# GpSimd takes the gate multiply and the shift add of three norms

**Trace summary.** The page is one execution under the profiler, slowest core; times in us unless marked ns, Lnnn a source line. Parts: engine busy times, 40 slices in busy tenths (PEclk is TensorE's granted clock), DMA queues, the critical chain, the costliest instruction groups (busy, mean ns, idle before and its releaser), DMA issues. The chain is left out here.

```text
span 3373.1 us, 42285 instructions
## 1 busy us (share of the span) xinstructions
PE 2734.3 (81%) x16276; PEld 1611.9 (48%) x16276; DVE 1040.3 (31%) x2048; ACT 735.8 (22%) x1436; POOL 428.1 (13%) x568
## 2 busy tenths in 40 slices
PE   6886975878888885696886999994688985999993
PEld 5685763653333334474653433431576773333331
DVE  3534337431111114527434111112522644111113
ACT  3412234221000003314512000001311742000001
POOL 0132000101111111000100111112000510111111
PEclk9897986889999997797997999997799997999997
DMA  4002438469999985321238999996301118999995
GB/s 128 11 10 102 139 109 288 179 249 411 407 408 410 415 343 206 120 93 28 76 121 360 403 410 413 415 412 260 99 25 45 30 60 342 404 414 415 416 421 207
DMA packets 218279, 826.99 MB, mean 245 GB/s; under 512 B 60267, under 2 KB 85099, under 8 KB 138204
## 3 DMA queue, kind: packets, MB, share of 16 engines
q1 hardware_dynamic: 186300, 722.27, 54.7%
q0 software_dynamic: 31776, 101.96, 8.2%
HBM read 784.29 MB, written 67.08 MB: 252 GB/s over the span
## 5 line engine op out<-in xcount | busy, mean ns | idle before, releaser
L2405 PE MATMUL f1e_psum_up<-f_raw,f1e_xT 128*64 128x512 f32 x712 | 212.1, 654 | 42.0 <-DMA f_raw<-in_w_up_dram 33.4
L2405 PE MATMUL f3e_psum_up<-f_raw,f3e_xT 128*64 128x512 f32 x640 | 155.1, 608 | 13.1 <-DMA f_raw<-in_moe_w_dram 13.1
L254 PE MATMUL l_psum_acc<-l_w_hi,m_hT_hi 128*128 128x512 f32 x288 | 116.6, 405 | 29.7 <-DVE l_w_lo L248 29.7
L2405 PEld LDWEIGHTS f1e_psum_up<-f_raw,f1e_xT 128*64 128x64 f32 x712 | 61.1, 148 | 135.4 <-issue 132.6
L255 PE MATMUL l_psum_acc<-l_w_lo,m_hT_hi 128*128 128x512 f32 x288 | 114.1, 396 | 0.0
L256 PE MATMUL l_psum_acc<-l_w_hi,m_hT_lo 128*128 128x512 f32 x288 | 114.1, 396 | 0.0
L2405 PE MATMUL f2e_psum_up<-f_raw,f2e_xT 128*64 128x512 f32 x432 | 102.9, 608 | 8.5 <-DMA f_raw<-in_moe_w_dram 8.5
L2260 POOL DMA_INDIRECT f_xin<-hbuf,g_src x98 | 93.8, 957 | 124.1 <-DVE g_src L2145 72.1
L2494 ACT ACTIVATE f2e_xT<-f2e_psum_xT 128x512 f32<-128x512 f32 (+1 forms) x33 | 22.3, 675 | 362.1 <-PE f2e_psum_xT L2373 362.1
L2494 ACT ACTIVATE f3e_xT<-f3e_psum_xT 128x512 f32<-128x512 f32 (+1 forms) x33 | 21.4, 649 | 335.5 <-PE f3e_psum_xT L2373 335.5
L248 DVE TENSOR_TENSOR l_w_lo<-l_raw,l_w_hi 128x512 fp32r<-128x512 f32 x70 | 47.9, 691 | 134.2 <-ACT l_w_hi L243 134.1
(11 more groups left out here) (887 smaller groups left out, 6094.3 us busy)
## 6 DMA issues: line engine op xcount, KB each, us to landing
f_raw<-in_moe_w_dram SPq DMA_DIRECT2D x209, 1024.0 KB, 28.1
c_y<-in_moe_w_dram SPq DMA_DIRECT2D x64, 1024.0 KB, 27.5
f_raw<-in_w_gate_dram SPq DMA_DIRECT2D x45, 1024.0 KB, 28.7
f_raw<-in_w_up_dram SPq DMA_DIRECT2D x44, 1024.0 KB, 29.3
f_raw<-in_w_down_dram SPq DMA_DIRECT2D x43, 1024.0 KB, 29.5
c_rows<-in_moe_w_dram SPq DMA_DIRECT2D x41, 1024.0 KB, 28.5
f2e_raw<-in_moe_w_dram SPq DMA_DIRECT2D x40, 1024.0 KB, 28.2
f3e_raw<-in_moe_w_dram SPq DMA_DIRECT2D x30, 1024.0 KB, 27.8
```

The source lines that it names most:

```text
L254: pe.matmul(out, lh, rh, start=first, stop=False)
L2405: mm = pe.matmul(out[lo:lo + HALF, :], x[:, kk * HALF:(kk + 1) * HALF], w[z][:, k * FF:(k + 1) * FF], start=(kk == 0), stop=(kk == KD - 1))
```

**Old kernel.**

| | before |
|---|---|
| time, median of 3 runs | 3377.19 us (3376.76 to 3380.34) |
| the profiled execution, its own time | 3374.9 us |
| its span in the trace | 3373.1 us |
| TensorE busy | 2734.3 us (81%) |
| VectorE busy | 1040.3 us (31%) |
| ScalarE busy | 735.8 us (22%) |
| GpSimd busy | 428.1 us (13%) |
| phase `np`: first ScalarE work to last split | 1281.67 to 1305.27 us |
| phase `ne`: first ScalarE work to last split | 1388.36 to 1418.18 us |
| phase `no`: first ScalarE work to last split | 2345.24 to 2393.70 us |
| phase `nf`: first ScalarE work to last scaling | 3347.98 to 3370.02 us |

**Task.**

```python
def rmsnorm(x, g):
    xf = x.astype(jnp.float32)
    y = xf * lax.rsqrt(jnp.mean(xf * xf, axis=-1, keepdims=True) + EPS)
    return (y * g.astype(jnp.float32)).astype(x.dtype)

def modulate(h, shift, scale):
    return h * (1 + scale) + shift
```

**Change tried.** In every norm phase that has a gate or a shift, GpSimd now does those two operations; VectorE's combine is cut in two (`vector`, then `added`), and `added(t)` is placed later in VectorE's order. GpSimd's next gather (`refill`) stands behind the gate multiply of tile t+2 and the shift add of tile t.

```diff
-        if mix:
+        shifted = [t for t in range(n) if SH[which[t]] is not None]
+        if mix or shifted:
             @block.gpsimd
             def _(pool):
-                mix.pool(pool)
+                if mix:
+                    mix.gated(pool, 0)
+                    mix.gated(pool, 1)
+                for t in range(n):
+                    if mix and t + 2 < n:
+                        mix.gated(pool, t + 2)
+                    if t in shifted:
+                        pool.wait_ge(scaled, shifted.index(t) + 1)
+                        pool.tensor_tensor(H[:, t, :], H[:, t, :], SH[which[t]][:, :], ALU.add).then_inc(h_done, 1)
+                    if mix:
+                        mix.refill(pool, t)
...
             if mix:
                 mix.vector(v, link, 0)
                 mix.vector(v, link, 1)
+                mix.added(v, 0)
             mean(0)
             for t in range(n):
                 i = which[t]
                 if mix and t + 2 < n:
                     mix.vector(v, link, t + 2)
+                if mix and t + 1 < n:
+                    mix.added(v, t + 1)
                 if t + 1 < n:
                     mean(t + 1)
...
-                if SH[i] is not None:
-                    link(ins)
-                    ins = v.tensor_tensor(H[:, t, :], H[:, t, :], SH[i][:, :], ALU.add)
-                ins.then_inc(h_done, 1)
+                ins.then_inc(scaled if SH[i] is not None else h_done, 1)
...
-    def pool(self, pool):
-        for t in range(self.DEEP, len(self.xs)):
-            pool.wait_ge(self.used, t - self.DEEP + 1)
-            self.gather(pool, t)
+    def refill(self, pool, t):
+
+        if t + self.DEEP < len(self.xs):
+            pool.wait_ge(self.used, t + 1)
+            self.gather(pool, t + self.DEEP)
+
+    def gated(self, pool, t):
+        if self.rows:
+            i = [k for k, r in enumerate(self.rows) if r is self.gates[t]][0]
+            if t == 0:
+                pool.wait_ge(self.g_in, 16 * len(self.rows))
+            pool.wait_ge(self.both, t + 1)
+            acc = self.first[t % 2]
+            pool.tensor_tensor(acc[:, :], acc[:, :], self.G[i], ALU.mult).then_inc(self.gate_done, 1)
...
-        link(v.scalar_tensor_tensor(out=acc[:, :], in0=self.Y[t % self.DEEP][1], scalar=self.R.wts[:, 1, t:t + 1],
-                                    in1=acc[:, :], op0=ALU.mult, op1=ALU.add))
+        v.scalar_tensor_tensor(out=acc[:, :], in0=self.Y[t % self.DEEP][1], scalar=self.R.wts[:, 1, t:t + 1],
+                               in1=acc[:, :], op0=ALU.mult, op1=ALU.add).then_inc(self.both, 1)
+
+    def added(self, v, t):
+        acc = self.first[t % 2]
+        v.wait_ge(self.both, t + 1)
         if self.rows:
-            i = [k for k, r in enumerate(self.rows) if r is self.gates[t]][0]
-            if t == 0:
-                v.wait_ge(self.g_in, 16 * len(self.rows))
-            link(v.tensor_tensor(acc[:, :], acc[:, :], self.G[i], ALU.mult))
+            v.wait_ge(self.gate_done, t + 1)
         v.tensor_tensor(self.xs[t], self.xs[t], acc[:, :], ALU.add).then_inc(self.used, 1)
```

More of the change, by code:

```diff
@@ L287, in norm_phase @@
         pt = [s.ps(f"pt{i}", 2) for i in range(2)]
-        ssq_done, ms_done, root_done, h_done = (s.sem(k) for k in ("ssq", "ms", "root", "h"))
+        ssq_done, ms_done, root_done, h_done, scaled = (s.sem(k) for k in ("ssq", "ms", "root", "h", "scaled"))
         t_done, evac_a, evac_v, v_own = (s.sem(k) for k in ("t", "eva", "evv", "vown"))
@@ L2626, in place @@
         self.first = [s.sb(f"first{i}", [P, D]) for i in range(2)]
-        self.first_done, self.used = s.sem("first"), s.sem("used")
+        self.first_done, self.used, self.both, self.gate_done = (s.sem(k) for k in ("first", "used", "both", "gated"))
     def load_rows(self, sp):
```

**Forecast.** VectorE, nearly always busy, was taken to bound the norm phases. Losses of 23 us in no, 8 in nf, 3 in np and 1 in ne made 35: 3377.2 + 35 = 3412 us; predicted 3411, between 3396 and 3425.

**After the run.** Change in run time: +1.6%.

The change made the kernel slower: 3429.99 us (median of 4 runs, 3428.59 to 3439.44) against 3378.77 us (median of 4 runs, 3376.76 to 3381.06). The ratio is 1.0158, with a 95% interval of 1.0143 to 1.0173, so 51.2 us by the medians.

The account below looks back on a forecast made before the run.

Parts of the forecast that it names:

- the gather held behind GpSimd's arithmetic: In no and nf, gathers go out later, behind GpSimd's gate multiply and, in no, shift add; phases end 23 and 8 us later.
- the square sums that VectorE's new order exposes: Square sum now straight behind each add: about 3 us in np with the later add, part of 8 us in nf.
- 3 us with the later add: In np, which gains nothing, the later add and exposed square sums together cost about 3 us.
- GpSimd's arithmetic relieves VectorE: Ten gate multiplies and twelve shift adds of 1.22 us leave VectorE in the norm phases, at most 27 us.
- counted on from the first combine: In no: gates 0 and 1 done at 2353, shift 0 at 2362, tile 3's combine at 2369 instead of 2360.42.
- forecast +23: Phase no ends about 23 us later: tile 3's combine comes late, then tiles 4 and 5 each wait a round.
- the terms that the forecast named for a round: For tiles 4 and 5 in no: combine, add, square sum, scaling, shift 2.5, gather 2.6, landing 5, some 14 us a tile.
- forecast +8: In nf the gather moves from 3353.32 to about 3360.7, its combine from 3361.91 to 3367; the end moves by 8 us.
- forecast +1: In ne GpSimd keeps pace, and the longer tail costs 1 us.
- The opposite case: Gathers land before VectorE wants them despite later issue, its relief mostly shows, about 3360 us; faster was given 4%.

**Why the prediction was right in direction and too small.**

The forecast was 3411 us (its sum, 3377.2 + 35, gives 3412), with a range of 3396 to 3425 and 90% for slower; 3430.0 us were measured. It had the direction and two of the mechanisms, the gather held behind GpSimd's arithmetic and the square sums that VectorE's new order exposes. It lacked a third, that GpSimd's arithmetic and VectorE's operations hold each other up, and the size came out too low: +35 us forecast, +51 measured. The loss lies in four norm phases: np (four tiles, combine only) went from 23.6 to 28.8 us, ne (six tiles, shift only) from 29.8 to 31.8, no (six tiles, combine, gate and shift) from 48.5 to 77.8, and nf (the last, four tiles, combine and gate) from 22.0 to 35.4.

**The main cause.** About half of the loss is the place of the gather in GpSimd's order. With the gather of tile t+3 put ahead of GpSimd's gate multiply and shift add, and all else as in the changed kernel, the time was 3403.7 us, 26.3 less than 3430.0; the phases no and nf alone account for 24.6 of it. In the changed kernel the gather of tile 3 went out 19.9 us into no and not 5.3, and the three late gathers then went out 14.6 and 15.0 us apart, in a closed loop: gather and landing 6.4 to 6.8, combine and add, square sum and scaling, shift add 2.35, next gather. VectorE waited 25.1 us for gathered rows in that phase and not at all before. With the gather late, cutting GpSimd's arithmetic to 8 columns still left that phase at 61.0 us; with the gather early as well it fell to 45.0.

**The new order on VectorE was the second cause.** The prediction named the exposed square sums in np, in nf and in the rounds of no, but gave them a price of their own in np only, 3 us with the later add; np took 5.2 more. VectorE waited there four times for a square sum, 5.0 us together, and not once before. With only the new order kept, and gate, shift and an early gather as before, the kernel took 3396.8 us against 3377.2: 19.6 us, of which no had 8.4, nf 6.0 and np 5.1. Taken one after the other, the three steps are: new order on VectorE 19.6, arithmetic moved to GpSimd with the gather early 6.9 (5.6 by the phases), gather held 26.3. Their sum, 52.8, is taken between runs of two occasions and stands beside the 51.2 measured at once; another sequence of the steps would share it out somewhat differently.

**That GpSimd's arithmetic relieves VectorE held only in part.** The 22 operations of 1.22 us, 27 us, did leave VectorE. But its busy time in the whole kernel fell only by 13.8 us, since its remaining operations took longer beside GpSimd: an add 3.28 us where it takes 1.22, a scaling 1.76 where it takes 1.28, another 3.33. No phase became shorter by it: even ne, where only the shift add moved, became 2.0 us longer. With the gather early and the new order on VectorE in both, the arithmetic on GpSimd in place of VectorE still cost 6.9 us.

**The step that failed** is the one that counted on from the first combine with the durations that operations have alone, as if GpSimd could work beside VectorE. I estimated 2.5 us or more for a GpSimd operation; alone it takes 2.33 to 2.37, so the rate was nearly right. But a multiply of GpSimd that started 0.16 us after a VectorE add took 3.26 us, and VectorE's first add, started under a multiply of GpSimd, took 3.28 us and not 1.22. These two alone are 3.0 us on the way to the first late gather.

In no (forecast +23, measured +29.3) the miss of 6.3 us has three parts. The first shift add was done 19.8 us into the phase and not 17, and the combine of tile 3 came at 26.3 us and not 23.8: 2.5 us. Near the end an add took 2.25 us and a scaling 2.07 in place of 1.22 and 1.28: 1.8 us. The other 2.0 us are for the most part a slip in the sum: the combines of tiles 3, 4 and 5 came 15.0 us apart and not the forecast 14, but the terms that the forecast named for a round (combine 1.28, add 1.22, square sum 1.2, scaling 1.28, shift 2.5, gather 2.6, landing 5) add up to 15.1 by themselves. In the round the scaling took 1.75 us and not 1.28, beside GpSimd's multiply, while gather and landing took 6.4 to 6.8 us and not 7.6.

In nf (forecast +8, measured +13.4) the gather went out 16.4 us into the phase and not 12.7, with the same two lengthened operations in front of it. Its rows were used 7.95 us later and not 6.3; 0.8 us of that is an issue that took 1.79 us under a scaling and not 0.97, and the rest of the longer landing stays open. In ne (forecast +1, measured +2.0) two scalings took 3.33 and 1.85 us in place of 1.28. With 5.2 for 3 in np, that is 49.9 against 35.

The share of this exclusion was not run by itself at equal duration. What the runs show is that it exists: with GpSimd's operations replaced by fills that read nothing, VectorE's first add took 1.23 us beside them, and no VectorE operation of the four phases was lengthened.

**The opposite case,** in which the gathers land early enough in spite of their later issue and the time is 3360 us, did not occur. Holding each gather of the kernel before until the norm of the tile that had its buffer was finished, with no other change, took that kernel from 3377.2 to 3411.6 us. The rows of tile 3 had not been early by much: VectorE used them 9.85 us after their gather went out, where 6.4 us are enough, so they had some 3 us to spare, and the change sent that gather out 14.6 us later.

**What to carry to other kernels.**

The engine that issues the transfers into a ring of buffers can bound a phase, however idle it looks (GpSimd was busy for 13% of the span before): before work is put in front of its transfers, count the way from one gather to the next as a loop, with the landing in it (6.4 to 6.8 us from gather to use in no). Where both engines read SBUF, their work did not overlap here, so when work goes from VectorE to GpSimd, charge VectorE for the overlap as well. And an operation between a producer and a wait on another engine is worth its place: taking the next tile's combine out of the gap under the square sum cost 1.27 us of idle time a tile, with no work added.

**What the runs showed of the hardware.**

- **VectorE and GpSimd exclude each other when a two-input VectorE operation on SBUF meets a GpSimd operation that reads SBUF.** The durations fit one after the other and not a slower rate: GpSimd's 2.33 us became 3.26, and 8 columns (0.20 us alone) took 1.11 us beside an add with about 1.05 us left. Fills of GpSimd (0.95 us) and VectorE's splits out of PSUM (1.28 us for two halves of a tile, with or without a 2.35 us shift add beside them) were not lengthened. The Trainium skill says this on its page "SBUF — State Buffer", section "Who interferes with whom": the pair of ports that the two engines share is an exclusive lock for a whole instruction, and a VectorE instruction with two SBUF inputs contends with a GpSimd instruction that reads SBUF, not with one that only writes it. The durations here agree, but for the order of the two in the next point.
- **By the recorded starts, it is not always the first to start that goes first.** In the changed kernel with only its gathers put ahead of GpSimd's arithmetic, a scaling of VectorE (1.28 us alone) is recorded from 2373.27 on, before the multiply of GpSimd, and took 4.03 us; the multiply, started 0.59 us later behind a gather issue, took its bare 2.35. What the issue has to do with it is not shown: in the kernel before, an add started at 2352.79, 0.18 us after an issue, and took its 1.22 us.

```profile
2372.89 0.94 POOL L2650 DMA_INDIRECT c_y<-ybuf,g_f2slots  x1 [0.30 <-issue]
...
2373.27 4.03 DVE L408 SCALAR_TENSOR_TENSOR no_h<-g_ctx,no_ss,c_rows 128x1024 f32<-128x1024 f32 x1
2373.86 2.35 POOL L2667 TENSOR_TENSOR no_first<-no_first,c_rows 128x1024 f32<-128x1024 f32 x1
```

- **The issue of an indirect gather is held up too.** It takes 0.94 to 0.99 us beside an idle VectorE and 1.7 to 2.0 us when it starts early under a two-input VectorE operation; with only 0.14 us of the operation left it took 0.95 (three times in no of the kernel before). In the same kernel one started at 2370.81 under an add that ended at 2371.73, and took 1.78 us: 0.92 to that end and 0.86 more. The kernel before has the same, with 1.74 us for the gather of tile 3 in no.

```profile
2368.38 3.35 DVE L2688 TENSOR_TENSOR g_x<-g_x,no_first 128x1024 f32<-128x1024 f32 x1
...
2370.81 1.78 POOL L2650 DMA_INDIRECT c_y<-ybuf,g_f2slots  x1 [0.15 <-issue]
```
